# Spreading the 16 sample rows of a decoder layer over more slots of the prompt tiles

## The chip, the cores and the metric

The kernel runs as one program on the 8 cores of one Trainium2 chip. Each core takes one of the 8 prompt sequences (2048 rows of 1024 numbers) and 16 of the 128 sample rows; the cores exchange nothing. The metric is device time in microseconds (us) of the slowest core. In the profile PE is the matrix engine (TensorE), PEld its weight loads, DVE the vector engine, ACT the scalar engine, POOL the GpSimd engine; SP issues most of the DMAs, and POOL issues the large weight loads, which turn f32 in HBM into bf16 in the on-chip memory.

## The reference

One layer, for prompts and samples alike, with modulation vectors per sequence (`mod = silu(c) @ w_ada + b_ada`, cut into sh1, sc1, gt1, sh2, sc2, gt2):

```
h = rmsnorm(x, g_mix) * (1 + sc1) + sh1
u, v, bg, cg, hin = split(h @ w_in)              # 5 x 512
v = rmsnorm per head (gelu(v)) ;  a = gelu(u) * (tril(w_s) mixed over chunks of 128 rows of v + b_s)
b = bg * short_conv(cg * hin)                     # width 3, causal
x = x + gt1 * (concat(a, b) @ w_out)
h2 = rmsnorm(x, g_ffn) * (1 + sc2) + sh2
x = x + gt2 * (relu(h2 @ w_ff1)^2 @ w_ff2) ;  y = rmsnorm(x, g_final)
```

A sample sequence is one row long; its convolution history comes from `state_conv`, and its normalised v row and new history are outputs too.

## The kernel before

Phase A makes the first half of the layer (up to `x + gt1 * mix`), phase B the feed-forward half; between them x goes through HBM (`x_scr` in the profile). The prompt is cut into 8 tiles of 256 rows, each of two halves of 128 rows. The program is written out in one order; every engine takes its own instructions in that order, and waits come from a record of who last wrote or read a buffer.

`A_tile` (L754 on) writes one prompt tile. It first issues the DMAs that load the next tile's x (`A_load`), then the v products (L548) with gelu and squares on ACT (L551, L553), then four groups `A_bch_c` (three products C, h, B at L651; ACT copies C at L656, DVE multiplies at L659, ACT L664 and DVE L667 make the convolution, DVE L672 closes). Between them stand the head norm of v (`A_v_chain1`: DVE L564, L566, POOL L568; `A_v_chain2`: DVE L577, L582, POOL L584), the u products (L607, gelu L610), and the row norm of the next tile, `A_s1_stats`: ACT L444 squares each half of the next tile's x, so ACT waits there until that x has landed; DVE L446 and POOL L448 finish it. The tile ends with the spatial mix (L691 to L693, DVE L696), the next tile's modulation (DVE L456, L459), the output projection (PE L713, DVE L718, POOL L720), the next tile's transposes (PE L473, ACT L477), and the write of x to HBM by SP. `A_xreload` loads a tile's x a second time for the residual sum. The products share 8 banks, handed out in turn, so a product waits until the product 8 places earlier has been read.

The sample rows go through the same functions with 16 rows. Their calls are made in slots of the prompt tiles: `A_tile` calls `ex()` at three places (after the next tile's row norm, after the first two u products, after the last two), and `sample_stages` fills the slots of tiles 3 to 6: E1 (constants, x, row norm) in tile 3, E3 (v products and the whole head norm) in the last slot of tile 4, E4 (4 u products and 4 groups) in tile 5, E6 (output projection and history) in tile 6. The sample constants are loaded by four DMAs (`load_mod_consts`, the third being g_mix); DVE L296 joins two of them, and x of the samples is loaded after that into the buffer that held one of them.

The feed-forward weight w_ff1 (`w_ff` in the profile, as w_ff2 is) comes in 8 pieces of 1 MB that POOL issues. `emit_wff1_early`, after tile 2, issues the pieces from number KLATE = 3 on, which is 5; `emit_wff1_late`, after tile 6, issues the first 3, whose space holds the sample buffers until then. Phase B needs all 8 for its first product.

Of the kernel before, what the change touches and what calls it, by code (L numbers as in the profile page):

```python
# [6 lines left out]
F32 = mybir.dt.float32  # L7
# [10 lines left out]
DA = 512  # L18
# [128 lines left out]
def build_nc():  # L147
# [12 lines left out]
    g_mix = din("g_mix", [1, D]); w_ada = din("w_ada", [D, 6 * D]); b_ada = din("b_ada", [1, 6 * D])  # L160
# [115 lines left out]
    def load_mod_consts(kind, gT, gB_, shT, shB_, gtT, gtB_, tmp, tmp_b, gsrc, base, part="all"):  # L276
        if kind == "p":
            rows = slice(0, 128)
            def src(i):
                return mod_scr[0:1, (base + i) * D:(base + i + 1) * D].partition_broadcast(128)  # L280
            gs = gsrc.partition_broadcast(128)
        elif kind == "p16":
            rows = slice(0, 16)
            def src(i):
                return mod_scr[0:1, (base + i) * D:(base + i + 1) * D].partition_broadcast(16)
            gs = gsrc.partition_broadcast(16)
        else:
            rows = slice(0, 16)
            def src(i):
                return mod_scr[32:48, (base + i) * D:(base + i + 1) * D]  # L290
            gs = gsrc.partition_broadcast(16)
        if part in ("sg", "all"):
            S.dma("sp", shT[rows, :], src(0), [mod_bufs[base + 0]], [shB_], shB_.name)
            S.dma("sp", tmp[rows, :], src(1), [mod_bufs[base + 1]], [tmp_b], tmp_b.name)
            S.dma("sp", gT[rows, :], gs, [], [gB_], gB_.name)
            S.op("dve", lambda e: e.scalar_tensor_tensor(out=gT[rows, :], in0=tmp[rows, :], scalar=1.0, in1=gT[rows, :],  # L296
                                                         op0=ALU.add, op1=ALU.mult),
                 reads=[tmp_b, gB_], writes=[gB_])
        if part in ("gt", "all"):
            S.dma("sp", gtT[rows, :], src(2), [mod_bufs[base + 2]], [gtB_], gtB_.name)  # L300
# [182 lines left out]
    def A_load(tl):  # L483
        B = tl["B"]
        P, NSUB = tl["P"], tl["NS"]
        tl["xs1"] = []
        for j in range(NSUB):
            xt, xb = B["xs1"][j % len(B["xs1"])]
            tl["xs1"].append((xt, xb))
            srcrows = x_p[tl["row0"] + j * P: tl["row0"] + (j + 1) * P, :] if tl["kind"] == "p" else x_s  # L490
            S.dma("sp", xt[0:P, :], srcrows, [], [xb], xb.name)

    def A_s1_stats(tl, j):
        B = tl["B"]
        P = tl["P"]
        xt, xb = tl["xs1"][j]
        hbt, hbb = B["hbs"][j % len(B["hbs"])]
        tl.setdefault("hb", {})[j] = (hbt, hbb)
        tl.setdefault("rs", {})[j] = modulate_stats(xt, xb, P, hbt, hbb, norm_stats)

    def A_s1_mod(tl, j):
        B = tl["B"]
        P = tl["P"]
        xt, xb = tl["xs1"][j]
        hbt, hbb = tl["hb"][j]
        rs, rs_b = tl["rs"][j]
        modulate_apply(xt, xb, P, rs, rs_b, *B["g1"], *B["sh1"], hbt, hbb, tmpA, tmpA_b)
# [244 lines left out]
    def A_tile(tl, nxt, extra, pre_nxt=None, nxt_loaded=False):  # L752
        NSUB = tl["NS"]
        NN = nxt["NS"] if nxt is not None else 0  # L754

        def ex():
            if extra:
                extra.pop(0)()
        if pre_nxt is not None:
            pre_nxt()  # L760
        if nxt is not None and not nxt_loaded:
            A_load(nxt)
        for j in range(NSUB):
# [12 lines left out]
        A_xreload(tl)
        ex()
        A_bch_c(tl, 2)
        if NSUB > 1:
            A_v_chain2(tl, 1)  # L780
        A_u_c(tl, 2)
        A_u_c(tl, 3)
        ex()
        A_bch_c(tl, 3)
        for j in range(NSUB):
            A_spatial(tl, j)
        for j in range(NN):
            A_s1_mod(nxt, j)
        jobs = [(j, n) for j in range(NSUB) for n in range(2)]
        for (j, n) in jobs[:-1]:  # L790
            A_wout(tl, j, n)
        for j in range(NN):
            A_s1b(nxt, j)
        A_wout(tl, *jobs[-1])
        if tl["kind"] == "s" or tl["last"]:
            A_convout(tl)
# [22 lines left out]
    wff1_state = {}  # L819

    wff1_src = w_ff1.rearrange("(k p) n -> p k n", p=128)
    KLATE = 3

    def emit_wff1_early(old1):
        wff1_t = arena[:, 0:8 * DFF * 2].bitcast(BF16)
# [50 lines left out]
    def alloc_sample_bufs():  # L876
        old1 = R1.reset()
        al = lambda nm, n, dt: R1.alloc(nm, [128, n], dt)
        xs_s = al("xs_s", D, F32); hb_s = al("hb_s", D, BF16)
        g1s = al("g1s", D, F32); sh1s = al("sh1s", D, F32); gt1s = al("gt1s", D, F32)  # L880
        hT_s = al("hT_s", 8 * 16, BF16); vn_s = al("vn_s", 2 * DA, BF16)
        uT_s = al("uT_s", 64, BF16); aT_s = al("aT_s", 64, BF16); bT_s = al("bT_s", 64, BF16)
        z_s = al("z_s", 4 * 16 * 3, F32); C_s = al("C_s", 16, F32); acc_s = al("acc_s", 16, F32)
        allb = [xs_s, hb_s, g1s, sh1s, gt1s, hT_s, vn_s, uT_s, aT_s, bT_s, z_s, C_s, acc_s]
        alias_after([b for _, b in allb], old1)
        assert R1.off <= KLATE * DFF * 2, R1.off
        sample_ex["old1"] = old1
        sample_ex["sbufs"] = [b for _, b in allb]
        return dict(xs1=[xs_s], xs2=[xs_s], noreload=True, hbs=[hb_s], g1=g1s, sh1=sh1s, gt1=gt1s, hT=[hT_s],
                    vgs=[vgs[1]], sqvs=[sqvs[1]], vn=[vn_s], uT=uT_s, z=z_s, Csb=[C_s], accb=[acc_s], aT=aT_s, bT=bT_s)  # L890

    def sample_stages():
        BS = tS["B"]
        xs_s, xs_sb = BS["xs1"][0]
        E1 = lambda: (load_mod_consts("s", *BS["g1"], *BS["sh1"], *BS["gt1"], xs_s, xs_sb, g_mix, 0),
                      A_load(tS), A_s1_stats(tS, 0))
        E2a = lambda: A_s1_mod(tS, 0)
        E2b = lambda: A_s1b(tS, 0)
        E3 = lambda: (A_v_mm(tS, 0), A_hist(tS), A_v_chain1(tS, 0), A_v_chain2(tS, 0))
        E4 = lambda: ([A_u_c(tS, c) for c in range(4)], A_xreload(tS), [A_bch_c(tS, c) for c in range(4)])  # L900
        E5 = lambda: A_spatial(tS, 0)
        E6 = lambda: (A_wout(tS, 0, 0), A_wout(tS, 0, 1), A_convout(tS))
        nop = lambda: None
        return {3: [E1, nop, E2a], 4: [E2b, nop, E3], 5: [E4, nop, E5], 6: [E6, nop, nop]}

    sample_ex = {}
    for i, tl in enumerate(tilesA):
        nxt = tilesA[i + 1] if i + 1 < ntile else None
        extra = []
        if i == 0:  # L910
            extra = [lambda: setup_late(), lambda: None, lambda: pop_ada(2)]
        elif i in (1, 2):
            extra = [lambda: pop_ada(1), lambda: pop_ada(1), lambda: pop_ada(1)]
        elif i in sample_ex:
            extra = sample_ex[i]
        A_tile(tl, nxt, extra)
        if i == 2:
            assert ada_seq["c"] == 12
            setup_sample()
            tS["B"] = alloc_sample_bufs()  # L920
            sample_ex.update(sample_stages())
            emit_wff1_early(sample_ex["old1"])
        if i == 6:
            emit_wff1_late(sample_ex["sbufs"] + sample_ex["old1"])

    wff1_v = wff1_state["v"]
# [259 lines left out]
```

How the kernel before makes its waits and increments, by code:

```python
        def replay(name, eng, final=False):  # L1120
            for waits, fn, inc in S.ops[name]:
                for s, v in waits:
                    eng.wait_ge(sems[s], v)
                ins = fn(eng)
                ins.then_inc(sems[inc[0]], inc[1])
            if final:
                for s in sorted(S.out_sems):
                    eng.wait_ge(sems[s], S.dma_tot[s])
```

## Time and profile before

| | us |
|---|---|
| median of 2 timed runs | 1012.69 (1010.33 to 1015.05) |
| the profiled execution, its own time | 1011.07 |
| its span on the slowest core, from first to last instruction | 1009.5 |
| spans of the 8 cores | 984.1 to 1009.5 |
| PE busy of the span | 797.4 (79%) |
| DVE, ACT, POOL busy | 424.4, 255.5, 155.1 |

The profiled execution's time lies 1.6 us above its span and 1.6 us below the median of the timed runs. All windows below are in us from the start of the span of core 1, the slowest. A busy PE includes matmuls that wait inside its pipeline, so the share alone does not say how near it is to its peak.

### The profile page before, as it was taken

The numbers are of one execution on the slowest core, as the hardware profiler recorded it, in microseconds if no ns is written. First come the engines' busy times: TensorE is split into PE (matmuls) and PEld (weight loads), VectorE is DVE, ScalarE is ACT, GpSimd is POOL, SyncE is SP. The second block draws the span as 40 slices with busy tenths as digits, with TensorE's granted clock in tenths as the row PEclk, the third lists the DMA queues.
The fourth block names the chain that finished last, engine by engine and source line by source line (L and its number), as shares of the span: only waits on it lengthen the run. The fifth ranks groups of instructions, "written<-read, shape, count | busy, mean of one in ns | idle before, by whom it ended". The sixth has DMA issues, their size and how long they took to land.

```text
span 1009.5 us, 16380 instructions; the slowest of 8 cores (984.1 to 1009.5 us)
## 1 busy us (share of the span) xinstructions
PE 797.4 (79%) x5572; PEld 511.6 (51%) x5572; DVE 424.4 (42%) x795; ACT 255.5 (25%) x584; POOL 155.1 (15%) x178
## 2 busy tenths in 40 slices
PE   0554597993385898970759979999999999999996
PEld 0123255552253566540644764584857658485762
DVE  0122345552456474541462352372634537263432
ACT  0111222320223323210330331150433315043220
POOL 4201313431123324332000000000000000000000
PEclk9657698997687899885788989999999999999998
DMA  8999998419520304378990100010102001010101
GB/s 159 163 155 167 199 189 155 135 52 177 129 98 30 127 1 129 78 156 218 170 170 22 64 2 22 24 48 22 64 1 84 1 22 63 21 64 1 43 2 42
DMA packets 40607, 87.55 MB, mean 87 GB/s; under 512 B 2686, under 2 KB 23176, under 8 KB 39454
## 3 DMA queue, kind: packets, MB, share of 16 engines
q0 software_dynamic: 25136, 36.70, 24.9%
q1 hardware_dynamic: 15390, 49.80, 15.5%
q8 instruction: 46, 0.75, 0.3%
q14 instruction: 35, 0.29, 0.1%
HBM read 105.04 MB, written 18.19 MB: 122 GB/s over the span
## 4 chain that ended last, share of the span: by engine, by line
PE 50%; DMA 15%; DVE 13%; issue 10%; ACT 5%; POOL 4%; another core or an unknown queue 1%; SPq 1%; DVEq 1%; ACTq 0%; POOLq 0%
PE ps L1059 24%; PE ps L1030 12%; PE ps L713 5%; DMA arena<-x_p 3%; DVE arena L1036 3%; DMA arena<-w_ada 3%; DMA arena<-g_mix 3%; PE ps L651 3%; DVE arena L456 3%; DMA arena<-w_s 2%; DVE arena L667 2%; PE ps L255 2%; ACT arena L1035 1%; DMA mod_scr<-arena 1%; DMA arena<-x_scr 1%
## 5 line engine op out<-in xcount | busy, mean ns | idle before, releaser
L1059 PE MATMUL ps<-arena 128*128 128x512 bf16 (+1 forms) x1088 | 238.5, 381 | 16.3 <-DMA arena<-w_ff 11.1
L1030 PE MATMUL ps<-arena 128*128 128x256 bf16 (+1 forms) x2304 | 237.0, 264 | 17.9 <-ACT arena L1035 13.7
L1030 PEld LDWEIGHTS ps<-arena 128*128 128x128 bf16 x2304 | 208.4, 99 | 46.9 <-issue 20.4
L1059 PEld LDWEIGHTS ps<-arena 128*128 128x128 bf16 (+1 forms) x1088 | 105.8, 98 | 146.6 <-issue 21.0
L1036 DVE TENSOR_TENSOR arena<-arena 128x256 bf16<-128x256 f32 (+1 forms) x288 | 111.4, 396 | 64.0 <-ACT arena L1035 44.8
L1035 ACT ACTIVATE arena<-ps 128x256 f32<-128x256 f32 (+1 forms) x288 | 99.2, 361 | 125.0 <-DVE arena L1036 91.2
L651 PE MATMUL ps<-arena 128*128 128x256 bf16 (+1 forms) x864 | 101.4, 275 | 28.6 <-DVE arena L659 8.1
L651 PEld LDWEIGHTS ps<-arena 128*128 128x128 bf16 x864 | 80.5, 103 | 49.2 <-issue 35.2
L981 ACT ACTIVATE arena<-arena 128x1024 bf16<-128x1024 f32 (+3 forms) x34 | 35.8, 1054 | 261.6 <-DVE arena L1066 244.0
L985 POOL TENSOR_TENSOR arena<-arena 128x1 f32<-128x1 f32 (+1 forms) x34 | 18.7, 551 | 508.8 <-DVE arena L983 508.8
L1064 DVE TENSOR_TENSOR arena<-ps,arena 128x512 f32<-128x512 f32 (+1 forms) x34 | 23.5, 690 | 167.5 <-PE ps L1059 164.0
L713 PE MATMUL ps<-arena 128*128 128x512 bf16 (+1 forms) x272 | 73.7, 433 | 23.0 <-DVE arena L696 23.0
L477 ACT ACTIVATE arena<-ps 128x1024 bf16<-128x1024 bf16 (+1 forms) x34 | 33.3, 979 | 116.5 <-PE ps L473 115.2
L713 PEld LDWEIGHTS ps<-arena 128*128 128x128 bf16 (+1 forms) x272 | 28.5, 108 | 62.5 <-issue 41.3
L720 POOL TENSOR_TENSOR arena<-arena 128x512 f32<-128x512 f32 (+1 forms) x34 | 42.9, 1266 | 101.4 <-DVE arena L718 99.8
L456 DVE SCALAR_TENSOR_TENSOR arena<-arena 128x1024 f32<-128x1024 f32 (+1 forms) x34 | 43.6, 1281 | 22.1 <-POOL arena L985 21.1
L607 PE MATMUL ps<-arena 128*128 128x256 bf16 (+1 forms) x288 | 32.9, 268 | 21.4 <-ACT arena L656 21.2
L473 PE MATMUL ps<-arena 128*128 128x128 bf16 (+1 forms) x272 | 19.5, 226 | 37.9 <-DVE arena L983 30.0
L667 DVE SCALAR_TENSOR_TENSOR arena<-arena 128x256 f32<-128x256 f32 (+1 forms) x72 | 34.2, 475 | 28.8 <-ACT arena L664 22.4
L459 DVE TENSOR_TENSOR arena<-arena 128x1024 bf16<-128x1024 f32 (+1 forms) x34 | 42.4, 1248 | 3.9 <-DVE arena L456 0.9
L607 PEld LDWEIGHTS ps<-arena 128*128 128x128 bf16 x288 | 26.6, 100 | 25.8 <-issue 22.1
L255 PE MATMUL ps<-arena 128*48 128x512 bf16 x96 | 30.2, 472 | 11.0 <-DMA arena<-w_ada 11.0
(101 smaller groups left out, 536.8 us busy)
## 6 DMA issues: line engine op xcount, KB each, us to landing
arena<-x_p SPq DMA_DIRECT2D x32, 512.0 KB, 7.3
arena<-w_ff POOLq DMA_DIRECT2D x16, 1024.0 KB, 26.7
arena<-w_ada POOLq DMA_DIRECT2D x12, 1024.0 KB, 32.6
x_scr<-arena SPq DMA_DIRECT2D x16, 512.0 KB, 3.0
arena<-x_scr SPq DMA_DIRECT2D x16, 512.0 KB, 5.1
y_p<-arena SPq DMA_DIRECT2D x16, 512.0 KB, 2.6
arena<-w_in POOLq DMA_DIRECT2D x5, 1024.0 KB, 63.3
arena<-w_out POOLq DMA_DIRECT2D x2, 1024.0 KB, 82.5
```

The costliest lines, as they stand in the source:

```text
L255: ins = e.matmul(bk[0:48, :], lhsT=siluCT3[:, k, :], rhs=wt[:, k, :], start=(k == 0), stop=(k == 7))
L456: S.op("dve", lambda e: e.scalar_tensor_tensor(out=tmpT[0:P, :], in0=src[0:P, :], scalar=rs[0:P, 0:1], in1=gT[0:P, :], op0=ALU.mult, op1=A ...
L459: S.op("dve", lambda e: e.tensor_tensor(out=hbt[0:P, :], in0=tmpT[0:P, :], in1=shT[0:P, :], op=ALU.add), reads=[tmpT_b, shB_], writes=[hbb])
L607: ins = e.matmul(bk[:, 0:T], lhsT=w_in_v[:, k, lo + c * 128: lo + (c + 1) * 128], rhs=h3[:, k, :], start=(k == 0), stop=(k == 7))
L651: ins = e.matmul(bk[:, 0:T], lhsT=w_in_v[:, k, lo + c * 128: lo + (c + 1) * 128], rhs=h3[:, k, :], start=(k == 0), stop=(k == 7))
L667: S.op("dve", lambda e, jj=jj: e.scalar_tensor_tensor(out=a3, in0=z4[:, c, :, jj:jj + L], scalar=wconvT3[:, c, jj:jj + 1], in1=a3, op0=ALU ...
L713: ins = e.matmul(bk[0:P, :], lhsT=lh, rhs=w_out_v[:, k, n * 512:(n + 1) * 512], start=(k == 0), stop=(k == 7))
L720: S.op("pool", lambda e, tt=tt, n=n: e.tensor_tensor(out=xt[0:P, n * 512:(n + 1) * 512], in0=tt[0:P, :], in1=xt[0:P, n * 512:(n + 1) * 512 ...
L1030: ins = e.matmul(bk[:, 0:T], lhsT=wff1_v[:, k, f * 128:(f + 1) * 128], rhs=h3[:, k, :], start=(k == 0), stop=(k == 7))
L1035: S.op("act", lambda e, bk=bk, rt=rt: e.activation(out=rt[:, 0:T], in_=bk[:, 0:T], func=AF.Relu), reads=[bkb], writes=[rb])
L1036: S.op("dve", lambda e, rt=rt, f=f: e.tensor_tensor(out=f3[:, f, :], in0=rt[:, 0:T], in1=rt[:, 0:T], op=ALU.mult), reads=[rb], writes=[f1b])
L1059: ins = e.matmul(bk[0:P, :], lhsT=f3[:, k, j * P:(j + 1) * P], rhs=wff2_v[:, k, n * 512:(n + 1) * 512], start=(k == 0), stop=(k == 31))
```

## The change

The three slots of a tile become four (a new `ex()` after the last group), and the sample work is cut into 12 stages that fill the slots of tiles 3, 4 and 5; tile 6 has none left. The four DMAs of the sample constants are issued before tile 3, ahead of the loads of tile 4's x. The sample rows get buffers of their own for v and its squares (`vg_s`, `sqv_s`) in place of the prompt's second pair; with these the sample buffers reach into a fourth piece of w_ff1, so KLATE is 4: four pieces are issued after tile 2, and four later. The late ones are now issued after tile 5.

```diff
-        if part in ("sg", "all"):
+        if part in ("sg", "all", "sg_dma"):
             S.dma("sp", shT[rows, :], src(0), [mod_bufs[base + 0]], [shB_], shB_.name)
             ...
+        if part in ("sg", "all", "sg_op"):
             S.op("dve", lambda e: e.scalar_tensor_tensor(out=gT[rows, :], in0=tmp[rows, :], scalar=1.0, in1=gT[rows, :],
...
         A_bch_c(tl, 3)
+        ex()
         for j in range(NSUB):
             A_spatial(tl, j)
...
-    KLATE = 3
+    KLATE = 4
...
+        vg_s = al("vg_s", DA, F32); sqv_s = al("sqv_s", DA, F32)
...
-                    vgs=[vgs[1]], sqvs=[sqvs[1]], vn=[vn_s], uT=uT_s, z=z_s, Csb=[C_s], accb=[acc_s], aT=aT_s, bT=bT_s)
+                    vgs=[vg_s], sqvs=[sqv_s], vn=[vn_s], uT=uT_s, z=z_s, Csb=[C_s], accb=[acc_s], aT=aT_s, bT=bT_s)
...
-        E1 = lambda: (load_mod_consts("s", *BS["g1"], *BS["sh1"], *BS["gt1"], xs_s, xs_sb, g_mix, 0),
-                      A_load(tS), A_s1_stats(tS, 0))
-        E2a = lambda: A_s1_mod(tS, 0)
-        E2b = lambda: A_s1b(tS, 0)
-        E3 = lambda: (A_v_mm(tS, 0), A_hist(tS), A_v_chain1(tS, 0), A_v_chain2(tS, 0))
-        E4 = lambda: ([A_u_c(tS, c) for c in range(4)], A_xreload(tS), [A_bch_c(tS, c) for c in range(4)])
-        E5 = lambda: A_spatial(tS, 0)
-        E6 = lambda: (A_wout(tS, 0, 0), A_wout(tS, 0, 1), A_convout(tS))
+        CS = (*BS["g1"], *BS["sh1"], *BS["gt1"], xs_s, xs_sb, g_mix, 0)
+        st = [
+            lambda: (load_mod_consts("s", *CS, part="sg_dma"), load_mod_consts("s", *CS, part="gt")),
+            lambda: (load_mod_consts("s", *CS, part="sg_op"), A_load(tS)),
+            lambda: A_s1_stats(tS, 0),
+            lambda: A_s1_mod(tS, 0),
+            lambda: A_s1b(tS, 0),
+            lambda: (A_v_mm(tS, 0), A_hist(tS)),
+            lambda: A_v_chain1(tS, 0),
+            lambda: A_v_chain2(tS, 0),
+            lambda: ([A_u_c(tS, c) for c in range(4)], A_xreload(tS), A_bch_c(tS, 0), A_bch_c(tS, 1)),
+            lambda: (A_bch_c(tS, 2), A_bch_c(tS, 3)),
+            lambda: A_spatial(tS, 0),
+            lambda: (A_wout(tS, 0, 0), A_wout(tS, 0, 1)),
+            lambda: A_convout(tS),
+        ]
         nop = lambda: None
-        return {3: [E1, nop, E2a], 4: [E2b, nop, E3], 5: [E4, nop, E5], 6: [E6, nop, nop]}
+        st0, st = st[0], st[1:]
+        st += [nop] * (16 - len(st))
+        d = {3 + t: st[4 * t:4 * t + 4] for t in range(4)}
+        d["first"] = st0
+        return d
...
             sample_ex.update(sample_stages())
+            sample_ex["first"]()
             emit_wff1_early(sample_ex["old1"])
-        if i == 6:
+        if i == 5:
             emit_wff1_late(sample_ex["sbufs"] + sample_ex["old1"])
```

POOL, around the late pieces of w_ff1. Before they stand ahead of tile 7 (whose POOL work is the row after them and the two next ones); in the lists below L720 is the residual sum, L568 the head norm, L448 the row norm of the next tile.

```order
L720 TENSOR_TENSOR arena<-arena 128x512 x4
L102 DMA arena<-w_ff1 128x4096 x3
L568 TENSOR_TENSOR arena<-arena 128x8 x2
L584 TENSOR_TENSOR arena<-arena 128x512 x2
L720 TENSOR_TENSOR arena<-arena 128x512 x4
L965 MEMSET arena 128x128
```

With the change (where each line number from L296 on is one higher):

```order
L721 TENSOR_TENSOR arena<-arena 16x512 x2
L721 TENSOR_TENSOR arena<-arena 128x512 x4
L102 DMA arena<-w_ff1 128x4096 x4
L569 TENSOR_TENSOR arena<-arena 128x8 x2
L449 TENSOR_TENSOR arena<-arena 128x1 x2
L585 TENSOR_TENSOR arena<-arena 128x512 x2
L721 TENSOR_TENSOR arena<-arena 128x512 x4
```

Four pieces in place of three now stand one tile earlier, ahead of a tile that has a row norm of a next tile (L449), which tile 7 has not.

SP, from the end of tile 2 (`w_s` and `ncs` belong to the sample set-up) to tile 3. The first x_p row loads tile 4's x, x_s is the samples' x; before:

```order
L100 DMA arena<-w_s 16x8x1
L102 DMA ncs<-sconv 16x512
L102 DMA arena<-x_p 128x1024 x2
L102 DMA arena<-mod_scr 16x1024 x2
L102 DMA arena<-g_mix 16x1024
L102 DMA arena<-mod_scr 16x1024
L102 DMA arena<-x_s 16x1024
```

and with the change:

```order
L100 DMA arena<-w_s 16x8x1
L102 DMA ncs<-sconv 16x512
L102 DMA arena<-mod_scr 16x1024 x2
L102 DMA arena<-g_mix 16x1024
L102 DMA arena<-mod_scr 16x1024
L102 DMA arena<-x_p 128x1024 x2
L102 DMA arena<-x_s 16x1024
```

The four sample constants have moved ahead of the two halves of tile 4's x; x_s stays behind both.

DVE, tile 4, from the head norm of the tile's second half to the modulation of the next tile. Before:

```order
L577 TENSOR_TENSOR arena<-arena 128x512
L582 TENSOR_TENSOR arena<-arena 128x512
L564 TENSOR_REDUCE arena<-arena 16x8
L566 TENSOR_SCALAR arena<-arena 16x8
L577 TENSOR_TENSOR arena<-arena 16x512
L582 TENSOR_TENSOR arena<-arena 16x512
L587 TENSOR_TENSOR arena<-arena 16x512
L589 TENSOR_TENSOR arena<-arena 16x512
L591 TENSOR_TENSOR arena<-arena 16x512
L659 TENSOR_TENSOR arena<-ps,arena 128x256
L667 SCALAR_TENSOR_TENSOR arena<-arena 128x256 x2
L672 TENSOR_TENSOR arena<-ps,arena 128x256
```

With the change, from the sample reduction that now stands a group earlier:

```order
L565 TENSOR_REDUCE arena<-arena 16x8
L567 TENSOR_SCALAR arena<-arena 16x8
L660 TENSOR_TENSOR arena<-ps,arena 128x256
L668 SCALAR_TENSOR_TENSOR arena<-arena 128x256 x2
L673 TENSOR_TENSOR arena<-ps,arena 128x256
L578 TENSOR_TENSOR arena<-arena 128x512
L583 TENSOR_TENSOR arena<-arena 128x512
L578 TENSOR_TENSOR arena<-arena 16x512
```

A whole group of the prompt and half a head norm now lie between the sample reduction and the products that need its result; two sample groups (128x16 rows, from tile 5) have come in ahead of the spatial mix of tile 4.

## Rows read from the trace of the kernel before

**Rows 1.** Busy time by tile: length, PE, PEld, DVE, ACT, POOL busy (count), PEclk, DMA, GB/s.
```profile
185.70:221.50 35.80, 34.43 (x241) 21.68 (x242) 22.28 (x39) 11.67 (x23) 10.40 (x9) 1.00 0.25 82
221.50:292.50 71.00, 34.71 (x217) 21.21 (x218) 26.94 (x49) 12.48 (x25) 17.59 (x18) 0.71 0.62 128
292.50:336.80 44.30, 33.13 (x232) 20.70 (x233) 25.70 (x43) 13.15 (x28) 15.12 (x12) 0.85 0.21 74
336.80:377.90 41.10, 35.16 (x357) 24.88 (x358) 23.97 (x53) 13.97 (x35) 10.35 (x9) 0.92 0.19 70
377.90:418.10 40.20, 36.07 (x237) 22.00 (x238) 21.99 (x38) 11.92 (x24) 15.94 (x14) 0.87 0.31 95
```

**Rows 2.** The chain that ended last, tile 3: start us, us, what.
```profile
230.00 30.12 DMA arena<-g_mix
260.22 1.23 DVE arena L296
261.51 2.95 DMA arena<-x_s
...
266.45 0.43 DVE arena L659
```

**Rows 3.** Transfers of tile 4's x, issued in tile 3: issue ns, first and last start.
```profile
L102 SPq DMA_DIRECT2D arena<-x_p x2: 758/998/1239, 226.4 to 227.8; - x2
DMA to landing us min/median/max: 21.5/24.6/27.7
```

**Rows 4.** Timeline of ACT and DVE, tile 4: start us, us, what, [idle before <-releaser].
```profile
313.26 0.59 ACT L551 ACTIVATE arena<-ps 16x512 f32<-16x512 f32 x1 [1.82 <-DVE arena L577]
313.94 0.63 ACT L553 ACTIVATE arena<-arena 16x512 f32<-16x512 f32 x1
314.48 0.65 ACT L625 ACTIVATE arena<-arena 128x64 f32<-128x64 f32 x2
...
313.27 0.69 DVE L582 TENSOR_TENSOR arena<-arena 128x512 bf16<-128x512 f32 x1
317.50 0.68 DVE L577 TENSOR_TENSOR arena<-arena 16x512 f32<-16x512 f32 x1 [1.89 <-POOL arena L568]
322.30 0.41 DVE L659 TENSOR_TENSOR arena<-ps,arena 128x256 f32<-128x256 f32 x1
```

**Rows 5.** Timeline of DVE, tile 5: first sample group, and the next prompt group behind four of them.
```profile
348.34 0.15 DVE L446 TENSOR_SCALAR arena<-arena 128x1 f32<-128x1 f32 x1 [1.11 <-ACT arena L610]
349.32 0.18 DVE L659 TENSOR_TENSOR arena<-ps,arena 128x16 f32<-128x16 f32 x1 [0.83 <-ACT arena L656]
...
355.50 0.42 DVE L659 TENSOR_TENSOR arena<-ps,arena 128x256 f32<-128x256 f32 x1
```

**Rows 6.** Timeline of PE, tile 6: the samples' output projection.
```profile
384.05 3.62 PE L713 MATMUL ps<-arena 128*16 128x512 bf16 x16
```

**Rows 7.** Timeline of POOL, SP, ACT and DVE, turn from tile 5 to tile 6.
```profile
375.51 5.32 POOL L720 TENSOR_TENSOR arena<-arena 128x512 f32<-128x512 f32 x4 [10.27 <-DVE arena L718]
381.43 1.11 SPq L102 DMA_DIRECT2D arena<-x_p  x2
387.96 1.06 ACT L444 ACTIVATE arena<-arena 128x1024 bf16<-128x1024 f32 x1 [3.51 <-DMA arena<-x_p]
393.89 0.42 DVE L659 TENSOR_TENSOR arena<-ps,arena 128x256 f32<-128x256 f32 x1 [1.97 <-ACT arena L656]
```

**Rows 8.** Tile 7: late pieces of w_ff1 on POOL, and the transfers of x.
```profile
420.22 1.71 POOL L102 DMA_DIRECT2D arena<-w_ff  x3
L102 SPq DMA_DIRECT2D arena<-x_p x2: 333/358/382, 420.8 to 423.9; - x2
DMA to landing us min/median/max: 15.8/18.4/21.1
```

**Rows 9.** DMA queue of POOL, 215 to 280 us (packets, MB, share); busy time, 430 to 440 us.
```profile
q0 software_dynamic: 720, 5.24, 48.6%
430.00:440.00 10.00, 8.73 (x76) 6.47 (x74) 7.75 (x16) 2.19 (x6) 3.19 (x3) 1.00 1.00 185
```

More of the change, by code:

```diff
@@ L883, in alloc_sample_bufs @@
         z_s = al("z_s", 4 * 16 * 3, F32); C_s = al("C_s", 16, F32); acc_s = al("acc_s", 16, F32)
-        allb = [xs_s, hb_s, g1s, sh1s, gt1s, hT_s, vn_s, uT_s, aT_s, bT_s, z_s, C_s, acc_s]
+        vg_s = al("vg_s", DA, F32); sqv_s = al("sqv_s", DA, F32)
+        allb = [xs_s, hb_s, g1s, sh1s, gt1s, hT_s, vn_s, uT_s, aT_s, bT_s, z_s, C_s, acc_s, vg_s, sqv_s]
         alias_after([b for _, b in allb], old1)
```

## Prediction

> **What bounds the kernel now.** I read the busy time tile by tile first, since the change touches tiles 3 to 6 alone. A tile whose slots hold light work takes 35.8 us with PE busy 34.4 of it; tile 3 takes 71.0 with PE busy 34.7, and tiles 4, 5 and 6 take 44.3, 41.1 and 40.2 [rows 1]. So in tile 3 half the time is waiting, and nothing in phase A is long because there is too much work. The chain of waits, read next, says what tile 3 waits for: the load of g_mix, issued at 230.0, lands 30.1 us later, then DVE L296 (1.23), then the samples' x (2.95), and only then does the prompt's second group go on, DVE L659 at 266.45 [rows 2]. The transfers say why 30 us: five pieces of w_ff1 are under way, and the two halves of tile 4's x land 21.5 and 27.7 us after issue, at 247.9 and 255.5 [rows 3]; in tile 6 the first half was in use 6.5 us after its issue [rows 7]. They are 7.6 us apart, so beside w_ff1 half a tile of x costs 7.6 us after a first wait of about 14.
>
> The point to carry along: ACT squares the next tile's x inside the current tile (L444), so x landing late stops ACT, then DVE and PE behind it. Even with no w_ff1 beside it ACT idles 3.51 us for that x in tile 6 [rows 7]. There is no slack.
>
> The sum runs against the profiled execution, 1011.07 us, which is 1.6 below the median of the timed runs. Each tile's start hangs on the last products of the tile before, and phase B's loads on the end of tile 7, so I add what each tile gains or loses.
>
> **Tile 3.** The samples' four constants now go ahead of x on SP's queue. What they cost there: they came behind x and the third of them, g_mix, landed at 230.0 + 30.1 = 260.1 against 255.5 for x [rows 2, 3], so three take 4.6 and four about 6.1 us. One piece of w_ff1 fewer runs beside them and gives some back: I take x landing at 260.2. From the landing of the samples' x (264.5) to L659 at 266.45 it was 2.0 us [rows 2]; from x it is the same plus L296, whose data are there, 1.2: L659 at 263.4, 3.0 earlier. ACT then meets the samples' x in the second slot, a little before it is there, and loses about 0.3. **−2.7**; ends −7.5 (x not delayed at all) and −1.5 (no relief).
>
> **Tile 4.** The samples' head norm is spread over slots. Before, DVE had its last prompt row before it at 313.27 + 0.69 and took up the prompt again at 322.30, 8.3 us, of which 4.8 are the products from 317.50 on and 0.8 the reduction [rows 4]; the waits, 2.7 to 3, go (one for ACT, which had waited 1.82 for the shared v buffer, one of 1.89 for POOL's power). In their place ACT does gelu, square and history, 1.87 [rows 4], ahead of the second group, where DVE waits for ACT; a transpose copy of some 0.3 leaves that place. So about −0.8. But the new slot ahead of the spatial mix holds the four u products and two sample groups. A group costs DVE a quarter of 355.50 − 349.32, 1.54 [rows 5], and two 3.1; the spatial products of PE now start behind the samples' products, which need a bank that DVE frees last, some 1.1 more. **+3.4**; ends −0.8 (all of it beside other work) and +5.
>
> **Tile 5.** Four groups and u products took 348.34 to 355.50 from the row norm to the next prompt group, 7.2 us [rows 5]; two groups cost 3.1 plus a short start, so DVE has 3.9 less. The samples' output projection, 3.62 us of PE [rows 6], comes here from tile 6 and stands ahead of the last prompt group. PE's busy share was already 35.2 of 41.1 [rows 1], so I count two thirds of it, 2.4. **−1.5**; ends −3.9 and +1.
>
> **Tile 6.** The sample work goes; ACT's wait ahead of the second group (1.97 at L659 [rows 7], for the history copy behind POOL's sums) with it, and DVE's two products: worth 2.9 if x comes as before. But POOL now issues four pieces of w_ff1 right behind its last sum of tile 5, at 375.51 + 5.32 = 380.8, and SP issues tile 7's x at 381.43 [rows 7]. The same pair, 0.5 us apart, stands in tile 7 of the kernel before: pieces at 420.22, x at 420.8, landing 15.8 us later (the second, issued at 423.9, 21.1) [rows 8]. There it was the second copy of x, needed only at the tile's end, and no row norm of a next tile was waiting. In tile 6 the row norm waits. x lands at 381.43 + 15.8 = 397.2, its second half 7.6 later [rows 3], at 404.8; L659 2.0 later at 406.8, against 393.89 [rows 7]. **+12.9.** Behind L659 the tile's remainder is a chain of DVE and ACT that is the same in both. Bounds: −2.9 if x is not held up, +18.7 if its second half lands as in tile 3, 27.7 after an issue at about 382.0, plus 0.9. I take tile 7's row, since the same transfers meet there in the same order; tile 3's has two slow small transfers ahead of x.
>
> How two queues share the transfer engines is the size in question. By its rows POOL's queue moves packets of 5.24 MB / 720 = 7.3 KB at a full DMA share of about 185 GB/s [rows 9], and x goes in rows of 4 KB. Were the turns strictly packet by packet, x would get 4 / 11.3, about 65 GB/s, so 1.05 MB in 16 us: second half at 397.5, 7.3 earlier than I take. The Trainium skill states such a rule (DMA: Bandwidth & Descriptors, Queues, rings and completion order: an engine goes round the queues that have work, one packet each). The spacing of 7.6 us for 0.52 MB, 69 GB/s, agrees with it; the first half's 15.8 in place of some 8 does not, so I keep the row's time and make the even turns a rival.
>
> **At no cost.** Later pieces of w_ff1: tile 7's PE gains nothing from their absence, since x there was not waited for until the residual sum. Phase B: w_ff1 had landed before it either way. POOL's four issues (0.57 each by three in 1.71 [rows 8]) run ahead of the head norm of tile 6, when POOL idles; if that cover went, 2.3.
>
> **Sum.** −2.7 + 3.4 − 1.5 + 12.9 = +12.1; 1011.07 + 12.1 = **1023 us**. Its own range, with the smaller ends together, is 1016 to 1030.
>
> **Rivals.**
> 1. Even turns per packet. Tile 6 then costs 12.9 − 7.3 = 5.6 and the sum is +4.8: 1016. For it: the spacing; against it: the first half's 15.8. Chance 0.14, with 1011 to 1016.
> 2. Not slower: x gets ahead of w_ff1. POOL's pieces are issued one after another over some 2.3 us, x starts 0.5 us after the first; if x's transfers are taken up ahead of most of them, tile 6 gains its 2.9, and tile 3's load may come sooner too. −2.7 + 3.4 − 1.5 − 2.9 = −3.7: 1007; with tile 3's better end 1003. It decides as soon as x's second half lands before about 390. Against it: both places where the pair stands show x held up by 8 us or more [rows 3, 8]. Chance 0.13.
> 3. Harder collision: four loads of x (tile 7's and the second copy of tile 6's) meet four pieces, as in tile 3. Tile 6 +18.7, tile 4 +5, tile 3 −1.5, tile 5 +1: +23.2, 1034; half of it 1030. Chance 0.13 beyond 1030.
>
> The forecast keeps 0.60. The range that leaves out at most 2 in 10 runs from 1009 to 1031. What a measurement here tells from no change is about 2%, 20 us, so 992 to 1033: nearly all cases lie inside. Slower by more 0.09, faster by more 0.02 (it needs tile 3 to lose its whole wait for w_ff1, of which nothing in the change speaks), the same 0.89.
>
> **What would show it.** In the changed profile tile 6 should be the long one, some 53 us, with ACT idle for x_p by 15 us or more ahead of its row norm, and x landing 15 to 29 us after issue; tile 3 some 68, its L659 no longer behind x_s; tile 4 some 47 with no wait for POOL's power in the samples' norm; tile 5 some 39. If tile 6 is below 42 the collision did not happen and the forecast is wrong; if tile 3 falls below 64, x there was not delayed by the constants; if phase B changes its length, I overlooked a tie of w_ff1 to it.

## The result and the profile after

The changed kernel takes 1025.3 us (median of 11 runs) against 1013.3 for the kernel before beside it: a ratio of 1.0122, 95% interval 1.0091 to 1.0154. That is slower by 12 us, and within the 2% that counts as no change. Forecast were 1023 and +12.1. Times are medians of all executions, while ratios leave the slow ones out (1095 us among the ten of the kernel before), so a ratio need not be the quotient of the medians.

The profiled execution's slowest core is now core 6. The page's first two lines, then busy time tile by tile (same columns as [rows 1], tiles 3 to 6):

```profile
span 1019.9 us, 16371 instructions; the slowest of 8 cores (1002.9 to 1019.9 us)
...
PE 802.5 (79%) x5572; PEld 512.8 (50%) x5572; DVE 424.9 (42%) x795; ACT 255.3 (25%) x584; POOL 156.4 (15%) x178
```

```profile
222.40:290.00 67.60, 36.33 (x224) 21.77 (x225) 26.74 (x49) 12.64 (x26) 18.27 (x17) 0.72 0.54 117
290.00:340.40 50.40, 37.07 (x305) 23.47 (x306) 27.67 (x51) 14.40 (x35) 15.13 (x12) 0.80 0.21 71
340.40:378.30 37.90, 35.25 (x296) 22.94 (x297) 23.52 (x47) 12.83 (x28) 12.33 (x11) 1.00 0.21 74
378.30:429.90 51.60, 32.45 (x216) 20.67 (x216) 20.81 (x37) 11.33 (x23) 16.07 (x16) 0.80 0.70 145
```

Beside [rows 1], tile 6 has gone from 40.2 to 51.6 us while PE does less in it, 32.5 for 36.1, and the DMA engines are busy 70% of it, 31% before. Tile 3 is 3.4 shorter and still mostly waiting. The engines' total busy time is as before within 1%: the change moves waits.

One profile is one core; the cores differ by some us. So the length of each tile was also taken on all 8 cores, from a tile's first v product (L548 before) to the next tile's. Medians, here and for the experiments:

| run | time, us | ratio to before (95%) | tile 1 | 3 | 4 | 5 | 6 |
|---|---|---|---|---|---|---|---|
| before | 1013.3 | | 43.2 | 70.9 | 43.6 | 42.8 | 39.8 |
| the change | 1025.3 | 1.0122 (1.0091 to 1.0154) | 42.7 | 67.6 | 48.5 | 40.6 | 50.5 |
| e1 late pieces after tile 6 | 1010.2 | 0.9946 (0.9918 to 0.9974) | 44.2 | 66.1 | 47.9 | 41.0 | 36.3 |
| e2 last slot of tile 4 empty | 1025.6 | 1.0127 (1.0061 to 1.0193) | 43.4 | 67.6 | 44.1 | 45.5 | 50.3 |
| e3 x one tile ahead | 991.9 | 0.9773 (0.9726 to 0.9821) | 37.5 | 57.8 | 46.8 | 38.8 | 33.5 |
| e4 pieces one by one | 987.7 | 0.9742 (0.9694 to 0.9791) | 43.3 | 44.2 | 48.6 | 40.8 | 34.8 |
| e5 two late pieces, two later | 1025.4, one run | | 41.4 | 65.9 | 48.4 | 39.2 | 47.0 |
| e6 one late piece, three later | 1016.8, one run | | 41.2 | 67.0 | 48.2 | 39.2 | 40.6 |
| e7 constants behind x | 1028.0, one run | | 43.0 | 67.1 | 48.6 | 40.7 | 50.7 |
| e8 before, pieces one by one | 989.0 | 0.9751 (0.9733 to 0.9770) | 42.0 | 44.8 | 43.6 | 42.5 | 39.8 |
| e9 pieces, x and w_s | 975.4 | 0.9548 (0.9496 to 0.9601) | 37.7 | 40.0 | 45.5 | 37.3 | 33.6 |
| e10 x and w_s | 984.3 | 0.9656 (0.9605 to 0.9706) | 39.4 | 49.9 | 46.1 | 38.0 | 33.6 |
| e11 before, with e9's moves | 980.4 | 0.9602 (0.9561 to 0.9643) | 37.9 | 41.2 | 41.0 | 41.1 | 39.5 |

Tile 2 is 35.7 to 37.4 in all of them, tile 7 up to the first feed-forward product 65.9 to 68.6, and from there to the end it is 518 to 523 us. Tile 0 is 69.2 to 75.5, and its cores lie 4 to 11 us apart within one run, so an effect of the edits there could not be told.

Tile 6 of the changed kernel on core 6: the timeline of POOL, SP, ACT and DVE, the transfers of x, and the chain that ended last (start us, us, what).

```profile
381.66 2.25 POOL L102 DMA_DIRECT2D arena<-w_ff  x4
382.30 5.25 SPq L102 DMA_DIRECT2D arena<-x_p  x4
...
397.90 1.06 ACT L445 ACTIVATE arena<-arena 128x1024 bf16<-128x1024 f32 x1 [13.02 <-DMA arena<-x_p]
405.27 1.06 ACT L445 ACTIVATE arena<-arena 128x1024 bf16<-128x1024 f32 x1 [6.21 <-DMA arena<-x_p]
...
406.79 0.42 DVE L660 TENSOR_TENSOR arena<-ps,arena 128x256 f32<-128x256 f32 x1
```

```profile
DMA to landing us min/median/max: 15.5/26.0/30.9
```

```profile
382.78 22.40 DMA arena<-x_p
```

These answer to [rows 7] and [rows 8]. The pieces and x are issued 0.6 us apart; x's first half lands 15.5 us after issue, the second is on the chain for 22.4 us, and ACT stands idle for 13.0 and 6.2 us where it had waited 3.51. L660, the second group's first product, starts at 406.79; 406.8 was forecast. That the two agree so closely is chance: the forecast was made on core 1, and counted from the tile's start L660 comes at 25.1 to 29.0 us on the 8 cores (median 27.0), 28.5 on core 6, where 28.9 was forecast.

### The profile page after: what moved, and what is told of

The parts are those of the page before. It is cut to its first block, busy times and chain, and to the rows that moved or that the text cites. A ratio compares the mean times of both kernels' runs of the same rounds, so it can differ in the third digit from the quotient of the medians.

```text
span 1019.9 us, 16371 instructions; the slowest of 8 cores (1002.9 to 1019.9 us)
## 1 busy us (share of the span) xinstructions
PE 802.5 (79%) x5572; PEld 512.8 (50%) x5572; DVE 424.9 (42%) x795; ACT 255.3 (25%) x584; POOL 156.4 (15%) x178
## 4 chain that ended last, share of the span: by engine, by line
PE 53%; DMA 16%; DVE 11%; issue 8%; ACT 4%; POOL 4%; SPq 1%; another core or an unknown queue 1%; DVEq 1%; ACTq 0%; POOLq 0%
PE ps L1075 23%; PE ps L1046 14%; DMA arena<-x_p 7%; PE ps L714 5%; DMA arena<-w_ada 3%; PE ps L652 3%; DVE arena L457 3%; DMA arena<-w_s 2%; PE ps L255 2%; DMA arena<-x_scr 2%; DVE arena L1052 2%; POOL arena L721 2%; ACT arena L1051 1%; DVE arena L668 1%
## 5 line engine op out<-in xcount | busy, mean ns | idle before, releaser
L1075 PEld LDWEIGHTS ps<-arena 128*128 128x128 bf16 (+1 forms) x1088 | 105.9, 98 | 146.4 <-issue 20.9
L652 PE MATMUL ps<-arena 128*128 128x256 bf16 (+1 forms) x864 | 99.7, 273 | 43.6 <-DVE arena L660 18.3
L478 ACT ACTIVATE arena<-ps 128x1024 bf16<-128x1024 bf16 (+1 forms) x34 | 33.3, 979 | 118.6 <-PE ps L474 117.1
L714 PEld LDWEIGHTS ps<-arena 128*128 128x128 bf16 (+1 forms) x272 | 28.6, 109 | 51.9 <-issue 31.0
L457 DVE SCALAR_TENSOR_TENSOR arena<-arena 128x1024 f32<-128x1024 f32 (+1 forms) x34 | 43.6, 1282 | 21.8 <-POOL arena L1001 20.9
L474 PE MATMUL ps<-arena 128*128 128x128 bf16 (+1 forms) x272 | 19.5, 226 | 41.7 <-DVE arena L999 27.9
L668 DVE SCALAR_TENSOR_TENSOR arena<-arena 128x256 f32<-128x256 f32 (+1 forms) x72 | 34.2, 475 | 29.1 <-ACT arena L665 22.7
L608 PEld LDWEIGHTS ps<-arena 128*128 128x128 bf16 x288 | 27.2, 102 | 37.4 <-issue 32.9
L460 DVE TENSOR_TENSOR arena<-arena 128x1024 bf16<-128x1024 f32 (+1 forms) x34 | 42.5, 1249 | 4.2 <-DVE arena L457 1.3
L474 PEld LDWEIGHTS ps<-arena 128*128 128x128 bf16 (+1 forms) x272 | 17.3, 103 | 45.7 <-issue 43.9
```

The lines of the kernel that those rows point to most:

```text
L457: S.op("dve", lambda e: e.scalar_tensor_tensor(out=tmpT[0:P, :], in0=src[0:P, :], scalar=rs[0:P, 0:1], in1=gT[0:P, :], op0=ALU.mult, op1=A ...
L460: S.op("dve", lambda e: e.tensor_tensor(out=hbt[0:P, :], in0=tmpT[0:P, :], in1=shT[0:P, :], op=ALU.add), reads=[tmpT_b, shB_], writes=[hbb])
L474: ins = e.transpose(psb[:, k * P:(k + 1) * P], hbt[0:P, k * 128:(k + 1) * 128], ident[0:P, 0:P])
L608: ins = e.matmul(bk[:, 0:T], lhsT=w_in_v[:, k, lo + c * 128: lo + (c + 1) * 128], rhs=h3[:, k, :], start=(k == 0), stop=(k == 7))
L652: ins = e.matmul(bk[:, 0:T], lhsT=w_in_v[:, k, lo + c * 128: lo + (c + 1) * 128], rhs=h3[:, k, :], start=(k == 0), stop=(k == 7))
L668: S.op("dve", lambda e, jj=jj: e.scalar_tensor_tensor(out=a3, in0=z4[:, c, :, jj:jj + L], scalar=wconvT3[:, c, jj:jj + 1], in1=a3, op0=ALU ...
```

## The experiments

**e1: the late pieces back after tile 6.**

```diff
-        if i == 5:
+        if i == 6:
             emit_wff1_late(sample_ex["sbufs"] + sample_ex["old1"])
```

> The changed kernel with one thing undone: the four late pieces of w_ff1 are issued after tile 6 again. Theory (the pieces meet the load of tile 7's x, for which the row norm in tile 6 waits): tile 6 falls from 50.5 us (median of the 8 cores) to about 37, tile 7 keeps its length since nothing there waits for x early, and the time falls by 12 to 14 us to about 1012. Rival (the loss comes from the finer slots, and four pieces cost the same wherever they stand): tile 6 stays near 50 or tile 7 grows by the same 13, and the time stays at 1025.

Tile 6 fell to 36.3 and the time to 1010.2, 15 us under the changed kernel, a little more than expected; tile 7 up to the first feed-forward product went from 66.2 to 68.6. On its slowest core, core 7, ACT's two squares of x in tile 6 and POOL's pieces (timeline):

```profile
388.08 1.06 ACT L445 ACTIVATE arena<-arena 128x1024 bf16<-128x1024 f32 x1 [3.98 <-DMA arena<-x_p]
...
390.37 1.06 ACT L445 ACTIVATE arena<-arena 128x1024 bf16<-128x1024 f32 x1 [1.14 <-DMA arena<-x_p]
...
417.26 2.24 POOL L102 DMA_DIRECT2D arena<-w_ff  x4
```

The idle time ahead of the squares is 5.1 us in place of 19.2. The place of the pieces, not the slots, makes tile 6 long; with that undone the change is 0.5% faster than before.

**e5 and e6: fewer pieces beside x.** They dose the collision.

```diff
-        for k in range(KLATE):
+        late_pieces(0, 2)
+
+    def late_pieces(a, b):
+        for k in range(a, b):
             S.dma("pool", wff1_state["v"][:, k, :], wff1_src[:, k, :], [], [wff1_pb[k]], wff1_pb[k].name)
 ...
+        if i == 6:
+            late_pieces(2, KLATE)
```

This is e5; e6 has `(0, 1)` and `(1, KLATE)`.

> The changed kernel with two of the four late pieces of w_ff1 issued after tile 5 and two after tile 6. It measures how the delay of tile 7's x in tile 6 goes with the pieces that run beside it. Theory of the prediction (the first half of x waits about 8 us for what is queued ahead and then each half takes 7.6): with two pieces the second half still lands about 20 us after issue, and tile 6 is 47 to 49 us long (36.3 with none, 50.5 with four). Rival (even turns per packet, no first wait; the second half waits for as many bytes as are left): 15 to 16 us after issue and tile 6 at 42 to 44.

> The same with one piece after tile 5 and three after tile 6. Theory of the prediction: the first half of x still waits for the piece ahead of it, then runs alone; second half about 12 to 14 us after issue, tile 6 at 40 to 42. Rival (even turns): about 11 us, tile 6 at 39. Third (a first wait that does not go with the pieces at all): second half above 17, tile 6 above 45.

From SP's issue of x to the start of ACT's two squares, median of the 8 cores: no piece (e1) 6.4 and 7.7 us, one piece 11.0 and 12.4, two 13.0 and 18.7, four 14.3 and 22.7. Tile 6: 36.3, 40.6, 47.0, 50.5. ACT's squares in e5 (core 6, two pieces) and e6 (core 3, one piece):

```profile
398.06 1.06 ACT L445 ACTIVATE arena<-arena 128x1024 bf16<-128x1024 f32 x1 [12.64 <-DMA arena<-x_p]
...
404.38 1.06 ACT L445 ACTIVATE arena<-arena 128x1024 bf16<-128x1024 f32 x1 [5.17 <-DMA arena<-x_p]
```

```profile
398.83 1.06 ACT L445 ACTIVATE arena<-arena 128x1024 bf16<-128x1024 f32 x1 [9.15 <-DMA arena<-x_p]
...
400.86 1.06 ACT L445 ACTIVATE arena<-arena 128x1024 bf16<-128x1024 f32 x1 [0.88 <-DMA arena<-x_p]
```

The prediction's sizes hold: 47 to 49 was expected for tile 6 with two pieces, 40 to 42 with one. The first half is used 4.6 us later with one piece beside it than with none, 7.9 us later with four, and the second follows 6 to 8 us behind the first where two or four pieces run, 1.3 or 1.4 where none or one does.

The prediction's estimate from even turns has the second half at 16 us for any number of pieces from two on; 18.7 and 22.7 were measured, so as a price the rows are better. The turns themselves were even, though not from the start. Packets, MB and share of SP's queue (q1) from 382 to 384 us, then of POOL's (q0) and SP's from 384 to 388 and from 388 to 405, on core 6 of the changed kernel:

```profile
q1 hardware_dynamic: 120, 0.49, 65.2%
...
q0 software_dynamic: 54, 0.44, 78.7%
q1 hardware_dynamic: 29, 0.05, 5.2%
...
q0 software_dynamic: 302, 2.21, 79.9%
q1 hardware_dynamic: 293, 1.07, 22.3%
```

SP issued x at 382.30. Up to 384 its queue is still busy with 0.49 MB, by size and order the write of tile 5's x to HBM (issued from 379.16); up to 388 it moves 0.05 MB beside 0.44 of the pieces. Only then does SP's queue get a packet for each of POOL's, 293 beside 302, and 1.07 MB, about the two halves of x, take 17 us. The Trainium skill (DMA: Bandwidth & Descriptors, Queues, rings and completion order) states such turns by packet, and the packets from 388 on agree with it. What the estimate lacked is the first 6 us. Why x gets so little from 384 to 388 is not shown.

**e3: x one tile ahead.** The pieces stay where the change puts them; x is requested before them.

```diff
-        if nxt is not None and not nxt_loaded:
+        if nxt is not None and "xs1" not in nxt:
             A_load(nxt)
 ...
             A_s1_mod(nxt, j)
+        if nxt is not None and nxt["i"] + 1 < ntile:
+            A_load(tilesA[nxt["i"] + 1])
```

> The changed kernel with the loads of x moved: each tile's x is requested right behind the modulation that frees its buffers, about 10 us before the end of the tile before, so ahead of the pieces of w_ff1; the pieces stay after tiles 2 and 5. Theory (what costs in tiles 3 and 6 is x held up by w_ff1): tile 6 falls from 50.5 to about 37 although all four pieces still run in it, tile 3 falls from 67.6 to 48 to 52 (the small w_s load and the constants still meet the pieces), the other tiles lose their 1 to 3.5 us of waiting for x, and the time falls to 980 to 995. Rival (the pieces slow the engines or the whole memory, not x): tiles 3 and 6 stay within 5 us and the time stays above 1015.

Tile 6 is 33.5 with all four pieces running in it (core 0: POOL, SP and ACT):

```profile
364.14 2.24 POOL L102 DMA_DIRECT2D arena<-w_ff  x4
...
353.49 3.07 SPq L102 DMA_DIRECT2D arena<-x_p  x2
...
368.47 1.04 ACT L445 ACTIVATE arena<-arena 128x1024 bf16<-128x1024 f32 x1
...
369.51 1.04 ACT L445 ACTIVATE arena<-arena 128x1024 bf16<-128x1024 f32 x1
```

Before the squares there is no idle time at all. So the pieces hurt tile 6 through x alone. They slow neither ACT nor DVE there: in tile 6 the mean of DVE's product L660 is 421 ns as in e1, which has no piece in it, and that of ACT's square is 1.04 us for 1.06. The time fell to 991.9, inside the 980 to 995, but tile 3 only to 57.8 where 48 to 52 was expected. Its waits there (DVE and ACT):

```profile
236.23 2.53 DVE L417 TENSOR_SCALAR arena<-arena 16x16 bf16<-16x16 f32 x8 [16.94 <-DMA arena<-w_s]
```

```profile
251.58 1.05 ACT L445 ACTIVATE arena<-arena 16x1024 bf16<-16x1024 f32 x1 [5.18 <-DMA arena<-x_s]
```

The 0.5 KB load of w_s and the samples' x still meet the pieces.

**e4: the pieces one by one,** each behind the row norm that waits for x. `wff1_piece()` issues the next piece and stands for the loops that issued them together.

```diff
 ...
+        elif i == 7:
+            extra = [lambda: None] * 4
+        if i in (3, 4, 6, 7):
+            extra[1] = lambda f=extra[1]: (f(), wff1_piece())
+            extra[2] = lambda f=extra[2]: (f(), wff1_piece())
```

> The changed kernel with the pieces of w_ff1 issued one by one: one each in the second and third slot of tiles 3, 4, 6 and 7, behind the row norm that waits for x. Theory (only pieces that run while x is awaited cost): tile 3 falls from 67.6 to about 42, tile 6 to about 37, tiles 4 and 7 keep their length, and the time falls by 35 to 40 us to about 987. Rival (a piece delays the second copy of x, the writes of x and the next tile's x just as much wherever it stands, some 6 us each): tiles 3, 4, 6 and 7 each cost 6 to 12 us for their two pieces, and the time stays above 1005.

987.7 was measured where 987 stood; tile 3 is 44.2, tile 6 34.8, tile 4 as long as with no piece in it, and tile 7, which now has two, 1.1 us longer (67.3 for 66.2). In tile 3 DVE now waits 4.7 us for w_s (core 2), in place of 16.9 in e3:

```profile
231.32 2.53 DVE L417 TENSOR_SCALAR arena<-arena 16x16 bf16<-16x16 f32 x8 [4.72 <-DMA arena<-w_s]
```

**e2: the slot ahead of the spatial mix in tile 4 left empty.**

```diff
             lambda: A_v_chain2(tS, 0),
+            lambda: None,
 ...
-            lambda: (A_wout(tS, 0, 0), A_wout(tS, 0, 1)),
-            lambda: A_convout(tS),
+            lambda: (A_wout(tS, 0, 0), A_wout(tS, 0, 1), A_convout(tS)),
```

> The changed kernel with the last slot of tile 4 left empty: the u products and the four sample groups both fall into tile 5 (two groups in its first slot with the u products, two in its second), the spatial mix in its third, the output projection and the history in its fourth. Theory (a sample group costs its 1.5 us of DVE chain wherever it stands, and the slot ahead of the spatial mix adds about 1 more for a bank): tile 4 falls from 48.5 to about 44, tile 5 grows from 40.6 to 44 or 45, and the time moves by less than 2 us. Rival (the slot ahead of the spatial mix is the dear one, since PE and DVE both stand at the end of their chain there): tile 4 falls to 44, tile 5 stays below 42, and the time falls by 3 to 5 us.

Tile 4 fell by 4.4, tile 5 grew by 4.9, and the time, 1025.6 for 1025.3, stayed as far as 4 runs show (the interval of the ratio, 1.0061 to 1.0193, is wider than the 2 us in question). By the tiles the theory holds: a sample group costs its chain wherever it stands.

**e7: the constants behind x.**

```diff
-            lambda: (load_mod_consts("s", *CS, part="sg_dma"), load_mod_consts("s", *CS, part="gt")),
-            lambda: (load_mod_consts("s", *CS, part="sg_op"), A_load(tS)),
+            lambda: None,
+            lambda: (load_mod_consts("s", *CS, part="sg_dma"), load_mod_consts("s", *CS, part="gt"),
+                     load_mod_consts("s", *CS, part="sg_op"), A_load(tS)),
```

> The changed kernel with the four sample constants requested behind tile 4's x again, in the first slot of tile 3; the rest of the slots as changed. Theory (tile 3 got its 3 us because the samples' x no longer stands on ACT's way to the second group; the order of the constants only trades places within the same bytes): tile 3 stays at 67 to 69. Rival (the order of the constants brings the gain): tile 3 goes back to 70 to 71.

Tile 3 is 67.1 against 67.6, so the order of the constants brings nothing. ACT's squares in tile 3 (core 6):

```profile
255.77 1.06 ACT L445 ACTIVATE arena<-arena 128x1024 bf16<-128x1024 f32 x1 [6.85 <-DMA arena<-x_p]
...
263.62 1.06 ACT L445 ACTIVATE arena<-arena 16x1024 bf16<-16x1024 f32 x1 [0.84 <-DMA arena<-x_s]
```

x's second half is there 4 us earlier than on core 6 of the changed kernel, and DVE waits for g_mix instead, 2.7 us ahead of L297. Against the kernel before, x's second half is used 0.3 us sooner after the tile's start (33.3 for 33.6, medians): one piece fewer beside it gave no more than that.

**e8: the kernel before, pieces one by one.**

```diff
 ...
+        for s in {3: (1, 2), 4: (1, 2), 5: (1,), 7: (0, 1, 2)}.get(i, ()):
+            extra[s] = lambda f=extra[s]: (f(), wff1_piece())
```

> The kernel before (its slots, its shared v buffers, KLATE 3), with the pieces of w_ff1 issued one by one: two each in the later slots of tiles 3 and 4, one in tile 5, three in tile 7. It tells what the finer slots are worth where w_ff1 is out of the way; the changed kernel with its pieces spread took 987.7. Theory (they are worth the 3 us of tile 3, 3 of tile 6 and 2 of tile 5, less the 5 of tile 4): tiles 3 to 6 take 171 to 177 us together against 168.4, and the time is 990 to 996. Rival (without w_ff1 in the way the old slots do as well or better): 988 or less.

989.0, between the two: the tiles 3 to 6 take 170.7 us together against 168.4 in e4, and the ratios, 0.9751 and 0.9742, cannot be told apart. With w_ff1 out of the way the whole change (slots, buffers, KLATE and where the pieces go) was worth some 2 us by the tiles, and nothing that the times can show.

**e10, e9 and e11: what is left.** e10 takes e3 and requests w_s ahead of tile 2; e9 adds e4's pieces; e11 puts the same moves on the kernel before.

```diff
-    def setup_sample():
+    def setup_sample_load():
         S.dma("sp", w00[0:16, :], w_s[:, 0, 0:1]...
         S.dma("sp", ncs[:, 0:512], sconv[:, 512:1024], ...
+
+    def setup_sample():
         for h in range(8):
 ...
+        if i == 2:
+            setup_sample_load()
```

> The changed kernel with x one tile ahead (991.9 us with that alone) and the w_s load ahead of tile 2, the pieces still after tiles 2 and 5. Tile 3 was 57.8 with x ahead, and DVE waited about 17 us there for w_s. Theory (behind w_s the sample constants are next, which also meet the pieces and land only some 20 us after issue): tile 3 falls by 3 to 6 only, to 52 to 55, and the time to 986 to 990. Rival (w_s was the last thing in the way): tile 3 falls by 10 or more, to 47 or less, and the time to 982 or less.

> The changed kernel with three moves: the pieces of w_ff1 one by one in the later slots of tiles 3, 4, 6 and 7; each tile's x requested behind the modulation that frees its buffers; the small w_s load of the samples ahead of tile 2. Theory (each removes a wait of its own: the pieces and x in tile 3 and 6, x in every tile, w_s in tile 3): tiles 1, 3, 4, 5 and 6 near 37.5, 38, 47, 39 and 34, and the time 968 to 975. Rival (with x early the pieces meet the second copy of x or the writes and the gains overlap): 980 or more.

> The same three moves on the kernel before, with its three slots and its shared v buffers (pieces: two in tiles 3 and 4, one in 5, three in 7). Theory (the finer slots are worth the 2 or 3 us that they showed with the pieces spread): 1 to 4 us slower than the changed kernel with the three moves. Rival (once no load is late, the old slots, which keep sample groups out of the end of a tile, are as good or better): equal or faster.

e10 missed both ways: tile 3 is 49.9 and the time 984.3, between theory and rival. Its waits in tile 3 (core 2: who waited for whom, us in total, times, longest) say that the theory's next wait is there, but smaller than put:

```profile
DVE arena L297 <- DMA arena<-g_mix: 6.2, 1, 6.2
ACT arena L447 <- DMA arena<-x_s: 6.0, 1, 6.0
```

e9 is the fastest version found, 975.4 us, 4.5% under the kernel before, at the edge of what was expected; its tiles are 37.7, 40.0, 45.5, 37.3 and 33.6. e11 is 5.0 us slower by the medians, a little more than the 1 to 4 put; its tiles 3 to 6 take 162.8 us against 156.4. The tiles speak for some 5 us that the change is worth when no load is late; the intervals of the two ratios (0.9496 to 0.9601 and 0.9561 to 0.9643) just overlap, so the times alone do not settle it.

## Why the prediction was right, and where not

The time, the sign and the cause were as forecast: 1025.3 for 1023, from x of tile 7 held up in tile 6. That the difference came out as 12.0 for 12.1 is in part luck. By its terms, with medians of 8 cores, the sum is 2 us short: tile 6 cost less than put and tile 4 more. The time is that of the slowest core, so the sum need not be its 12 us (the median spans of the two profiled executions, 1004.6 and 1014.3, are 9.7 apart):

| term | forecast | measured |
|---|---|---|
| tile 3 | −2.7 | −3.3 |
| tile 4 | +3.4 | +4.9 |
| tile 5 | −1.5 | −2.2 |
| tile 6 | +12.9 | +10.7 |
| sum | +12.1 | +10.1 |

**Tile 6** was priced by the one place where the same two transfers met [rows 8], and the landing came out within 1 us on the slowest core. The median core lost 2 us less: counted from the tile's start, ACT uses x's second half at 25.5 us and L660 starts at 27.0, where 26.9 and 28.9 were put. SP issued x 0.8 us sooner after the tile's start than on core 1 before (2.76 for 3.54), and the second half landed 0.7 sooner after its issue (22.6 for 23.4). e1 and e3 show the cause from two sides, e5 and e6 its dose. The three rivals on the collision's size fall: even turns (+5.6) lacked the first 6 us, x did not get ahead of the pieces (−2.9), and it was not the harder collision (+18.7); +10.7 was measured.

**Tile 3**: the chain that ended last in the changed profile, to be held against [rows 2], and the timeline of DVE and PE; the last line is the spatial mix of the kernel before (core 1):

```profile
231.58 28.21 DMA arena<-x_p
...
261.31 1.22 DVE arena L297
262.60 1.99 DMA arena<-x_s
...
266.57 0.44 DVE arena L660
```

```profile
262.45 0.40 DVE L660 TENSOR_TENSOR arena<-ps,arena 128x256 f32<-128x256 f32 x1
...
274.41 0.36 PE L474 MATMUL ps<-arena 16*128 16x16 bf16 x8 [5.80 <-DVE arena L460]
...
277.42 0.69 DVE L697 TENSOR_TENSOR arena<-ps,arena 128x512 bf16<-128x512 f32 x1 [0.61 <-PE ps L694]
...
279.32 0.69 DVE L697 TENSOR_TENSOR arena<-ps,arena 128x512 bf16<-128x512 f32 x1 [1.21 <-PE ps L694]
```

```profile
280.74 1.47 DVE L696 TENSOR_TENSOR arena<-ps,arena 128x512 bf16<-128x512 f32 x2
```

The samples' x now ends the wait of the third group, not of the second: L660 at 266.57 is a group further than L659 at 266.45 was, and the second group starts at 262.45. As forecast, the constants' new place gave with one hand and took with the other. But −3.3 for −2.7 hides two misses that nearly cancel. Counted from the tile's start (medians), the second group came 5.1 us sooner (39.3 for 44.4), where 3.0 was put: x's second half came only 3.1 later (36.7 for 33.6), where 4.7 was put. Then 1.8 us were lost again at a place that the prediction put at nothing: the samples' transposes (L474) fill the new slot ahead of the spatial mix, and DVE waits 0.61 and 1.21 us for it (before, 0.1 in all; medians). e7 shows that the gain is not the order of the constants; with 0.3 us for one piece fewer, what is left is the samples' x having left the first slot.

**Tile 4** holds the step that failed: "the waits, 2.7 to 3, go". Two thirds of them stayed. e2 splits the term: with the last slot empty, tile 4 is 44.1 us against 43.6 before, so the sample work in the slots before it cost 0.5 where −0.8 was put, and the last slot cost 4.4 where 4.2 was put. The miss is in the head norm's part. DVE and POOL in the samples' head norm and at the end of the tile (core 6):

```profile
310.40 1.65 POOL L569 TENSOR_TENSOR arena<-arena 16x8 f32<-16x8 f32 x1 [0.16 <-DVE arena L567]
...
314.43 1.26 POOL L585 TENSOR_TENSOR arena<-arena 128x512 bf16<-128x512 f32 x1 [2.38 <-DVE arena L583]
...
315.87 0.68 DVE L578 TENSOR_TENSOR arena<-arena 16x512 f32<-16x512 f32 x1 [1.58 <-POOL arena L585]
316.99 0.68 DVE L583 TENSOR_TENSOR arena<-arena 16x512 bf16<-16x512 f32 x1 [0.45 <-DVE arena L578]
...
326.60 0.69 DVE L697 TENSOR_TENSOR arena<-ps,arena 128x512 bf16<-128x512 f32 x1 [0.23 <-PE ps L694]
328.86 0.69 DVE L697 TENSOR_TENSOR arena<-ps,arena 128x512 bf16<-128x512 f32 x1 [1.56 <-PE ps L694]
```

POOL's power for the samples (L569) was long done, but the samples' first product (L578) writes the scratch buffer `tmpv`, which POOL's L585 of the prompt's second half still reads: 1.58 us in the place of the 1.89 [rows 4], on each of the 8 cores. The change gave the samples their own v and squares and left this buffer shared. The wait that stayed is enough for the norm's miss of 1.3; that it is the whole of it is argued, since no run gave the samples a scratch buffer of their own.

**Tile 5** gave 2.2 for 1.5. Its second group came 3.9 us sooner, as put, and the rest of the tile took 1.6 us longer, where 2.4 were put for the samples' output projection. Tile 7 and phase B, put at nothing, moved by 0.3 and −1.5 us.

**Not foreseen** was how much of the kernel hangs on the same wait: x is late in tile 1 too (43 us, 37 to 39 with x ahead), and the pieces cost tile 3 some 26 us (70.9 to 44.8 in e8). The prediction said that tile 3 waits for half its time; that this could be had by moving pieces was not its question.

## What to carry to other kernels

Before moving a bulk load earlier, look at which small loads are issued within its span and whether an engine stands in order behind one of them: here 4 MB issued one tile earlier cost tile 6 14 us through 1 MB of x (36.3 in e1, 50.5 with the change), and the same 4 MB spread behind the point where x is used cost next to nothing (e4). The best price for a new collision is a place in the same trace where the same two transfers already meet, even one where it does no harm. When a wait is taken away by giving buffers of their own to a stage, list every buffer that the stage still shares; here the next one in line took over most of the wait (1.58 of 1.89 us).

## What the runs showed of the hardware

- Two loads of 0.5 MB, issued 0.6 us behind bulk pieces of 1 MB: the first was used 4.6 us later than with no piece for one piece, 6.6 for two, 7.9 for four; the second followed 5.7 to 8.4 us behind it with two or four.
- Two queues with work took turns packet by packet: 302 packets beside 293 in 17 us. In the 4 us before, the queue of the pieces had moved 0.44 MB and the other 0.05.
- A load of 0.5 KB in 4-byte parts, w_s, landed 13.6 us after issue beside the pieces (e3) and 3.0 without them (e4), medians of 8 cores; it held DVE up for 16.9 us and 4.7.
- With the DMA engines busy 95% of the time, tile 6 was no longer than with half as many pieces: in e3 the stretch around it (core 0, same columns as [rows 1]) has them at 0.95, and the tile takes 33.5 us (median), 33.6 in e9 with two pieces in it.

```profile
364.00:398.00 34.00, 31.63 (x220) 20.39 (x219) 20.64 (x36) 11.60 (x24) 14.64 (x15) 0.90 0.95 177
```
